# First tile, first weights and first scales by transfers of their own, and 12 products of zeros for 24

### Which function is being tuned?

```python
def first_block(x, ...):
    h = x
    u = _rmsnorm(h, g_mix_pre[i])      # x * rsqrt(mean(x*x) + EPS) * g
    z = u @ w_in[i]
    a_b, a_c, a_x, q_lat, kv_lat, k_rope, gate_a, gate_b = jnp.split(z, split_pts, axis=-1)
    ya = a_b * _causal_dwconv3(a_c * a_x, conv_a_w[i])
    ...
```

### Which lines change?

The input tile 0 and the first three blocks of weights get transfers of their own, ahead of tile 1 and the other five blocks. `eps` moves beside the first scales, and these 9 columns are loaded alone on ScalarE's queue; the constants and the other columns move to the end of SyncE's first transfers. The waits follow: TensorE waits for the constants after the first stage, VectorE for the columns after the root, ScalarE before it. The products of zeros are 12 instead of 24.

```diff
--- before.py
+++ after.py
@@ -48,7 +48,7 @@
 LEVELS = 7
 SW = (1 + 2 + 3 + 4) * P
 T_LAG, V_LAG = 7, 8
-N_IDLE = 24
+N_IDLE = 12
 N_AGAIN = 9, 5
 
 C_TURN = 5
@@ -197,18 +197,20 @@
 def _column_layout():
 
     at, where = 0, {}
-    for name, n in [("mix_pre", 8), ("q_lat", 3), ("kv_lat", 2), ("mix_post", 8), ("ffn_pre", 8),
+    for name, n in [("mix_pre", 8), ("eps", 1), ("q_lat", 3), ("kv_lat", 2), ("mix_post", 8), ("ffn_pre", 8),
                     ("ffn_post", 8), ("ple_post", 8), ("conv_a", 3 * KC_), ("ffn0", 8 * KF_),
                     ("ffn1", 8 * KF_), ("ffn2", 8 * KF_), ("nmix0", 8), ("nmix1", 8), ("nmem0", 8),
                     ("nmem1", 8), ("nffn1", 8), ("nffn2", 8), ("nkv", 8), ("final", 8), ("cb1", 2),
                     ("cb2", 1), ("pos0", LP), ("pos1", LP), ("w2_0", NDH), ("w2_1", NDH),
-                    ("eps", 1), ("inv", 1), ("quarter", 1), ("halfpi", 1), ("sign", 1), ("valid", 1)]:
+                    ("inv", 1), ("quarter", 1), ("halfpi", 1), ("sign", 1), ("valid", 1)]:
         where[name] = at
         at += n
     return where, at
 
 
 COL, N_COL = _column_layout()
+
+N_SOON = COL["q_lat"]
 ROW = {"bgate": 0, "onorm": GH * GDK, "cb2r": GH * GDK + GDV}
 N_ROW = GH * GDK + GDV + NDH
 
@@ -682,10 +684,17 @@
         def load(unit, j):
             sp.dma_start(wraw[:, j % RAW, :], weights[unit]).then_inc(loaded[j], 16)
 
-        for j in range(4):
+        soon = WIDE * P
+        sp.dma_start(h[:, 0, :], x_t[:, 0, :]).then_inc(sem["in_first_x"], 16)
+        sp.dma_start(wraw[:, 0, 0:soon], weights[0, :, 0:soon]).then_inc(sem["in_first_w"], 16)
+        sp.dma_start(h[:, 1, :], x_t[:, 1, :]).then_inc(in_x[0], 16)
+        sp.dma_start(wraw[:, 0, soon:UNIT], weights[0, :, soon:UNIT]).then_inc(loaded[0], 16)
+        for j in range(1, 4):
             sp.dma_start(h[:, 2 * j:2 * j + 2, :], x_t[:, 2 * j:2 * j + 2, :]).then_inc(in_x[j], 16)
             if j < RAW:
                 load(j, j)
+        sp.dma_start(const[:, :], consts).then_inc(sem["in_const"], 16)
+        sp.dma_start(col[:, N_SOON:], cols[:, N_SOON:]).then_inc(sem["in_col"], 16)
         for j in range(RAW, RING):
             sp.wait_ge(sem["w_split"], j - RAW + 1)
             load(j, j)
@@ -721,9 +730,10 @@
 
         def split_first():
 
-            pool.wait_ge(loaded[0], 16)
             pool.sem_inc(sem["w_open"], 1)
-            for part, done in ((slice(0, WIDE * P), "w_first"), (slice(WIDE * P, UNIT), "w_split")):
+            for part, done, come in ((slice(0, WIDE * P), "w_first", sem["in_first_w"]),
+                                     (slice(WIDE * P, UNIT), "w_split", loaded[0])):
+                pool.wait_ge(come, 16)
                 nc.gpsimd.tensor_scalar(whi[:, 0, part], wraw[:, 0, part], 1.0, 1.0, ALU.mult, ALU.mult)\
                     .then_inc(sem["w_hi"] if done == "w_split" else sem["w_first"], 1)
                 pool.wait_ge(sem["w_hi"] if done == "w_split" else sem["w_first"], 1)
@@ -1218,8 +1228,8 @@
 
 
         idle(N_IDLE)
+        spread(xhi, xlo)
         pe.wait_ge(sem["in_const"], 16)
-        spread(xhi, xlo)
         xs += KD
         stationary(xhi, xlo, KD, 1, between={(0, 2): lambda: sum_features(KD), (0, 4): lambda: spread_roots(rstd)})
         stationary_loop(xhi, xlo, 2)
@@ -1788,8 +1798,6 @@
             t_add(2)
 
 
-        dve.wait_ge(sem["in_col"], 16)
-
         for k in range(KD):
             lows("mix_pre", k, k + 1)
             if k:
@@ -1797,6 +1805,8 @@
         add_square(False, of=ebank[2:])
         his += KD
         roots(rstd)
+        dve.wait_ge(sem["in_col"], 16)
+
         def angles():
 
 
@@ -2480,14 +2490,14 @@
         def tiles(x, count=KD):
             return [x[:, k, :] for k in range(count)]
 
-        load(col[:, :], cols, "in_col")
-        load(const[:, :], consts, "in_const")
-        act.wait_ge(sem["in_col"], 16)
+        load(col[:, 0:N_SOON], cols[:, 0:N_SOON], "in_soon")
+        act.wait_ge(sem["in_soon"], 16)
         warm(ACT.Sqrt)
         for k in range(KD):
-            act.wait_ge(in_x[k // 2], 16)
+            act.wait_ge(in_x[k // 2] if k else sem["in_first_x"], 16)
             ahead("mix_pre", k, k + 1, False)
             square(h[:, k, :], ebank[2:])
+        act.wait_ge(sem["in_col"], 16)
         root(rstd, D)
         for i in range(KC_):
             act.wait_ge(sem["prod_ready"], i + 1)
```

More of the change, by code:

```diff
@@ L543, in plain @@
         return ap.bitcast(F32)
-    names = ("w_open w_first w_split out_ready out_done w_used w_hi acc_free x_ready acc_ready ss_added rs_ready rt_ready rq_ready rs_taken "
+    names = ("in_first_x in_first_w in_soon w_open w_first w_split out_ready out_done w_used w_hi acc_free x_ready acc_ready ss_added rs_ready rt_ready rq_ready rs_taken "
              "o_free bc_ready sc_ready pn_ready act_copied dve_copied t_ready pv_done r_ready sc_clear kc_ready qn_ready cs_scored cp_ready cr_ready cn_ready ct_ready pc_ready mq_ready zw_ready in_w1 mm_ready x_free prod_ready tap_ready y_ready yh_ready mix_ready mh_ready in_rel in_bk in_const "
```

### What does the profiler show before the change?

The page is one execution under the profiler, slowest core; times in us unless marked ns, Lnnn a source line. Parts: engine busy times, 40 slices in busy tenths (PEclk is TensorE's granted clock), DMA queues, the critical chain, the costliest instruction groups (busy, mean ns, idle before and its releaser), DMA issues.

```text
span 2092.9 us, 30213 instructions
## 1 busy us (share of the span) xinstructions
PE 2073.2 (99%) x10292; PEld 1683.1 (80%) x10292; DVE 988.5 (47%) x1729; ACT 577.8 (28%) x1144; POOL 1282.1 (61%) x850
## 2 busy tenths in 40 slices
PE   9999999999999999999999999999999999999998
PEld 7888768888888887899888888888975488888887
DVE  4552464655552055456455555334367635555311
ACT  3211343422220044322342222000237622222100
POOL 6666537866667668432566666666555566666663
PEclk9999999999999999999999999999999999999999
DMA  5223373323333343211133233333410032333332
GB/s 177 93 91 98 94 91 124 111 91 100 98 101 108 105 142 94 79 61 41 50 92 98 93 100 93 108 104 135 144 51 2 3 99 91 100 91 100 101 103 78
DMA packets 55317, 195.25 MB, mean 93 GB/s; under 512 B 5923, under 2 KB 6115, under 8 KB 54980
## 3 DMA queue, kind: packets, MB, share of 16 engines
q1 hardware_dynamic: 49968, 179.85, 27.2%
q10 hardware_dynamic: 5268, 14.30, 3.2%
HBM read 188.10 MB, written 6.03 MB: 93 GB/s over the span
## 4 chain that ended last, share of the span: by engine, by line
PE 58%; issue 1%; DVE 1%; ACT 0%; POOL 0%; POOLq 0%; DVEq 0%; ACTq 0%
PE acc L848 16%; PE acc L851 16%; PE acc L852 16%; PE acc L1147 2%; PE sc L1166 2%; PE pp L1184 2%; PE acc L1382 1%; PE acc L918 0%; PE pp L1191 0%; DVE s_m L2052 0%; PE acc L1098 0%; PE acc L993 0%; PE acc L1304 0%; PE sc L1440 0%; PE pp L1053 0%
## 5 line engine op out<-in xcount | busy, mean ns | idle before, releaser
L719 POOL TENSOR_TENSOR wlo<-wraw,whi 128x1024 fp32r<-128x1024 f32 x334 | 805.8, 2413 | 27.9
L717 POOL TENSOR_SCALAR whi<-wraw 128x1024 fp32r<-128x1024 f32 x334 | 354.4, 1061 | 650.6 <-PE acc L848 597.2
L848 PE MATMUL acc<-xhi,whi 128*128 128x512 f32 x1776 | 697.6, 393 | 4.2 <-DVE tmp L1832 1.8
L851 PE MATMUL acc<-xhi,wlo 128*128 128x512 f32 x1776 | 692.7, 390 | 0.0
L852 PE MATMUL acc<-xlo,whi 128*128 128x512 f32 x1776 | 692.4, 390 | 0.0
L848 PEld LDWEIGHTS acc<-xhi,whi 128*128 128x128 f32 x1776 | 334.0, 188 | 81.2 <-issue 6.7
L852 PEld LDWEIGHTS acc<-xlo,whi 128*128 128x128 f32 x1776 | 334.2, 188 | 70.2
L851 PEld LDWEIGHTS acc<-xhi,wlo 128*128 128x128 f32 x1776 | 334.3, 188 | 68.1 <-issue 0.2
L848 PE MATMUL acc<-fhi,whi 128*128 128x512 f32 x528 | 205.4, 389 | 0.0
L851 PE MATMUL acc<-fhi,wlo 128*128 128x512 f32 x528 | 205.4, 389 | 0.0
L852 PE MATMUL acc<-flo,whi 128*128 128x512 f32 x528 | 205.4, 389 | 0.0
(11 more groups left out here) (390 smaller groups left out, 2456.2 us busy)
## 6 DMA issues: line engine op xcount, KB each, us to landing
wraw<-in_weights SPq DMA_DIRECT2D x335, 512.0 KB, 3.6
distances<-vr ACTq DMA_DIRECT2D x1, 3840.0 KB
toep<-distances ACTq DMA_DIRECT2D x4, 768.0 KB, 9.0
h<-in_x_t SPq DMA_DIRECT2D x4, 512.0 KB, 7.9
mem<-in_mem_t ACTq DMA_DIRECT2D x2, 1024.0 KB, 15.4
w<-in_weights ACTq DMA_DIRECT2D x1, 2048.0 KB, 11.2
out_t<-h SPq DMA_DIRECT2D x8, 256.0 KB, 2.2
dmf<-in_sums ACTq DMA_DIRECT2D x1, 576.0 KB, 4.7
```

The source lines that it names most:

```text
L717: nc.gpsimd.tensor_scalar(whi[:, j, :], wraw[:, j % RAW, :], 1.0, 1.0, ALU.mult, ALU.mult).then_inc(sem["w_hi"], 1)
L719: nc.gpsimd.tensor_tensor(wlo[:, j, :], wraw[:, j % RAW, :], plain(whi[:, j, :]), ALU.subtract).then_inc(sem["w_split"], 1)
L848: m = nc.tensor.matmul(o, a_hi, b_hi, start=start, stop=False)
L851: nc.tensor.matmul(o, a_lo, b_hi, start=False, stop=False)
```

### What were the times without the change?

| | before |
|---|---|
| time, median of 3 runs | 2090.34 us (2090.12 to 2090.89) |
| the profiled execution | 2094.72 us, span 2092.9 us |
| TensorE busy (PE) | 2073.2 us, 99% |
| GpSimd (POOL), VectorE (DVE), ScalarE (ACT) busy | 1282.1, 988.5, 577.8 us |
| transfers | 195.25 MB, mean 93 GB/s |

### What happened to the run time?

The kernel needs nearly the same time, 0.13% less.

The kernel after took 2088.31 us (median of 20 runs, 2086.68 to 2090.12), the kernel before, timed beside it, 2091.01 us (20 runs, 2088.28 to 2091.99). The ratio is 0.9987, with a 95% interval of 0.9981 to 0.9993: 1.5 to 4.0 us less, 2.7 us by the medians, within 0.2%.

What follows compares the result with a forecast made beforehand. TensorE was taken as the bound, busy 2073.2 of 2092.9 us, with time saved only where it waits. The first product moving from 9.60 to 6.3 us gains 3.3 us; 2090.3 - 3.2 = 2087.1 us, range 2085.2 to 2089.0.

Steps and rivals of the forecast that it cites:

- The first product at 6.3 us: Start: weights' split begins at about 4.6 us, first real product 1.75 us later instead of at 9.60, gaining 3.3 us.
- GpSimd's splits move up with it, a few tenths may be returned: First stage: splits and ScalarE's tile work come earlier too; later weights queued behind constants and columns may return a few tenths.
- Constants and columns in front of the third unit: SyncE's first transfers: later weights wait behind constants and columns in the same queue, which may return a few tenths.
- The way to a slower kernel: Weights behind constants and columns late for two units, 3 us each, half clock after each wait: 2095 us; slower 0.04.
- Nothing after this stage changes: After the first stage: the wait near 34 us and the half clock following it merely come 3 us earlier.
- The wait near 34 us: TensorE after the first stage, 0.43 us busy of 2: should merely come 3 us earlier.
- The half clock: TensorE after the wait near 34 us, clock 0.50: should come 3 us earlier; gain above 4.2 us needs it avoided.

Runs made afterwards that it cites:

- two further profiles: For 1.35 and 0.26 us: kernel after rerun unchanged, 2088.10 us; kernel after with VectorE's square of the factor reading one input from PSUM, 2088.45 us.
- a second profile: For the 3.00 us: kernel after run again unchanged, 2088.10 us against 2091.36 for before on that chip, ratio 0.9988.

### Why was the prediction right in its time and wrong in two of its steps?

The forecast was 2087.1 us (2085.2 to 2089.0), 3.2 us below before, with 80% on a change within 0.2%. Measured were 2088.31 us, 2.7 us less by the medians. The time is right, but by two errors that nearly cancel.

**The main cause.** The time at which the second unit of weights lands, and not the first product, bounds the start, so the change brings only 0.85 us up to the end of the first stage (1.35 and 0.26 us in two further profiles): TensorE's sum of the features, its first instruction after the 78 products of that stage, moved from 27.85 us to 27.00, 26.50 and 27.59. Most of the rest is a wait that went away by a shift in time: TensorE's 1.83 us near 34 us fell to about 0.2, because VectorE's square of the norm's factor no longer stood behind a whole split of GpSimd (1.05 us instead of 2.84). Together they put TensorE's product behind that wait 2.62 us earlier (35.57 to 32.95), and 3.00 us in a second profile; the time is 2.7 us less.

Both parts were also taken alone. With that VectorE product reading one input from PSUM, the kernel before kept its first stage (27.85 us), the product took 0.69 us and TensorE did not wait: so the wait is the collision. With the same edit in both kernels, the change was worth 0.8 us by the medians (2089.25 to 2088.45). With 24 zeros put back into the kernel after, the first product came 2.58 us later and the first stage ended only 0.19 us later, at 27.19 us, inside the 26.50 to 27.59 of the three profiles with 12. How the time divides is less sure: the kernel before with the collision alone taken out took 2089.25 us against 2090.27, an interval from 3.3 us less to 0.4 us more, and of the kernel before itself there is one profile, so how many of its executions have the whole wait is not known.

**The first product at 6.3 us: right in its time.** It came at 6.45 us (6.77 and 6.87 in two further profiles). The split of the first three blocks began at 4.45 us (4.6 forecast) and the 12 zeros ended at 5.97 us (about 6 forecast). The first real products follow each other at 0.23 us, which is the full clock, so fewer zeros did not cost the clock there. What TensorE waited for last (0.48 us) was VectorE's low part of the input tile, and no longer the split of the weights, as the forecast had it.

**"GpSimd's splits move up with it, a few tenths may be returned": wrong.** This is the first failed step. The gain was read off at the first product and carried to the end. GpSimd waited 1.21 us for the rest of the first unit and 1.35 us for the second; the second unit's split moved from 11.78 to 10.96 us and TensorE's use of it from 15.38 to 14.54 us, so 2.3 of the 3.15 us were given back within 8 us. Before, the second unit had landed by the time GpSimd came to it. After, its landing is the bound: in four profiles of these transfers its split began between 10.44 and 11.52 us, and the first stage ended 16.04 to 16.07 us behind it each time. The transfers ran at 244 to 307 GB/s between 4 and 8 us (258 to 334 in a second profile) instead of the 321 to 430 that the forecast took from before. The lower rates go with rows of 1.5 to 2.5 KB instead of 4 KB; with the first transfers whole again, 5 to 6 us ran at 414 GB/s and the second unit's split began at 10.28 us, though the first product came at 8.10. The transfers queued behind are a small part at most: with those held back the second unit's split still began at 10.51 us. No edit changed the size of the rows alone, so that it is the size, and not the number of transfers, was not shown.

**Constants and columns in front of the third unit: no loss.** It was split at 16.04 us and TensorE did not wait for it. The way to a slower kernel that the forecast named, two late units of 3 us each and half clock after them, did not come about; the waits that did come were 0.99 and 1.09 us, on the first two units, and the clock stayed full.

**"Nothing after this stage changes": wrong.** This is the second failed step. The wait near 34 us was expected to come 3 us earlier with its length unchanged. It depended on where GpSimd was in its splits when VectorE came to its product, and the change moved the two in opposite directions: VectorE's product came 0.83 us earlier (31.86 to 31.03) and GpSimd's low split of the sixth unit 1.18 us later (27.97 to 29.15), so that the product met the end of that split, where before it had met the beginning of the seventh unit's (31.77). GpSimd was later since the fifth unit's weights came later, its split beginning at 24.54 us, after 1.46 us of waiting for them, against 23.34 before. The forecast did not look at where the two would meet: this part of the gain is luck. In the five profiles with the constants and columns last and that product unchanged it took 0.69 to 1.45 us, and TensorE waited at most 0.46 us behind it. Wherever GpSimd's operation had begun first, the product ended 0.53 to 0.55 us after it: 34.15 to 34.70 us before, 31.53 to 32.08 and 31.16 to 31.70 in two profiles after, 32.14 to 32.67 with the 24 zeros. The Trainium skill, page SBUF — State Buffer, section "Who interferes with whom", says that a VectorE instruction with two SBUF inputs contends with a GpSimd instruction that reads SBUF, and that whichever is issued first keeps the port for its whole length. The traces agree in both directions: where VectorE began 0.03 us ahead, its product took 0.69 us and GpSimd's split 2.94 instead of 2.4.

**The half clock.** It stood in the profile of before (0.50 from 38 to 40 us) and was expected to come 3 us earlier. No profile of the kernel after has a half clock near there, nor has that of the kernel before without the collision, and in the difference of the two first profiles it accounts for about 1.6 us. How often it stands in executions of before is not known, so whether it has a part in the 2.7 us stays open.

### What carries over to other kernels?

When the first operand is made to come earlier, look next at the operands after it: the time at which the second and third land bounds the gain, and the first product's time alone says little. A gain of a microsecond or two in a kernel with splits on GpSimd can be a shift in who meets whom; look for an elementwise instruction whose length differs between two traces at the same shape, and give it a PSUM input if it has one at hand. Where a profile has stretches at half clock, find where they stand before its waits are carried over to the median time: here one stretch was worth 1.6 us, and the mean clock did not tell which executions had it.

### What was not expected of the hardware?

- A VectorE product of 128 x 512 with both inputs in SBUF took 0.69 to 2.84 us, by when it began against GpSimd's splits; with one input in PSUM it took 0.69 us in the middle of a GpSimd split of 2.40 us.
- TensorE went at full pace from the first real product at 6.45 us, after products of zeros from 1.07 to 5.97 us and 0.48 us of waiting.
- With first transfers of 192 to 320 KB in rows of 1.5 to 2.5 KB the rate between 4 and 8 us was 244 to 307 GB/s (258 to 334 in a second profile), where with rows of 4 KB it was 321 to 424. That the size of the rows is the reason was not shown.
- With nothing queued behind it, the second unit of weights still was not split before 10.51 us, though the rate had fallen to 61 GB/s between 9 and 10 us.
- The constants and columns came on ScalarE's queue before, and they slowed the weights on SyncE's: with them last and the transfers whole, the first split began at 6.37 us instead of 7.85. The Trainium skill, page DMA: Bandwidth & Descriptors, section "Issuing engines are not separate DMA queues", says that transfers run on the same 16 engines and interleave, whichever engine issues them; these two runs agree.
